# First block of a hybrid decoder layer: expert lists of the first tile published by quarters, its last heads worked off between the first gathers, and norms in two passes

### What is the reference?

```python
def peer(x, w_query, sub_keys, expert_down, expert_up):        # x: 1024 tokens x 1024
    q = (xt @ w_query).reshape(T, 8, 2, 128)
    half_scores = einsum("thpd,pnd->thpn", q, sub_keys)        # 2 x 128 scores per token and head
    half_vals, half_idx = top_k(half_scores, 16)
    cand_scores = half_vals[:, :, 0, :, None] + half_vals[:, :, 1, None, :]
    cand_idx = half_idx[:, :, 0, :, None] * 128 + half_idx[:, :, 1, None, :]
    top_scores, top_pos = top_k(cand_scores, 16)               # 8 heads x 16 experts per token
    experts, gates = take_along_axis(cand_idx, top_pos), softmax(top_scores)
    down, up = take(expert_down, experts), take(expert_up, experts)   # 16384 experts x 1024 each
    act = gelu(einsum("phkd,pd->phk", down, x))
    return einsum("phk,phkd->pd", gates * act, up)

def reference(...):
    ...                                      # window attention and retention, gated and merged
    x = layer_norm(ALPHA * x + merged @ w_out, ln_mix_gain, ln_mix_bias)
    x = layer_norm(ALPHA * x + peer(x, ...), ln_ffn_gain, ln_ffn_bias)
```

### Which lines change?

For block 0 alone, the mixer's parts are put in another order (`FIRST`). After the norm a new part "begin" publishes both tiles' normed rows and lays them out for the dot products. After every two heads there is a pick of a quarter (32) of the expert list, which is dealt out and published by itself, and a softmax and gates for these two heads. The parts up to the gates of the first quarter (`LEAD`) run ahead of everything; the rest (`FOLLOW`, heads 2 to 7) is dealt out over groups 0 to 30. The ranking of tile 1 of block 0 then takes one step every two groups from group 31 (before: every three from group 5), and the mixer of block 1 is spread over groups 36 to 121 (before: 9 to 121). Block 0 is taken out of the loop. In both norms, "subtract mean, times 1/sigma", "times gain", "plus bias" become "subtract mean, times gain" and "times 1/sigma, plus bias". One weight of the effort table goes from 4 to 7.

```diff
+FIRST = PARTS[:PARTS.index(("query", 0))] + [("begin",)] + [
+    p for h in range(PH) for p in [("query", h), ("halves", h)]
+    + ([("gates0", h // 2 - 1)] if h % 2 == 0 and h > 2 else [])
+    + ([("pick", 0, h // 2), ("softmax0", h // 2)] + ([("gates0", 0)] if h == 1 else []) if h % 2 else [])
+] + [("gates0", 3)]
+LEAD = FIRST[:FIRST.index(("gates0", 0)) + 1]
+FOLLOW = FIRST[len(LEAD):]
+FOLLOW_END = 30
+FIRST_TAIL_AT = [FOLLOW_END + 1 + 2 * n for n in range(len(TAIL))]
+FIRST_MIX_START = FOLLOW_END + 6
...
-    ("probs", 1, 1): 4, ("turn", 1, 1): 4, ("x1turn", 0): 5}
+    ("probs", 1, 1): 4, ("turn", 1, 1): 7, ("x1turn", 0): 5}
...
+        def follow(g, mix, done):
+            goal = sum(effort <= FOLLOW_EFFORT[-1] * (g + 1) / (FOLLOW_END + 1) for effort in FOLLOW_EFFORT)
+            while done[0] < goal:
+                next(mix)
+                done[0] += 1
...
-                    if g % TGROUPS == 0:
-                        pool.wait_ge(experts_published, at(b, TILES, t + 1))
+                    if not started(b) and t == 0:
+                        if g % (TGROUPS // 4) == 0:
+                            pool.wait_ge(experts_published, g // (TGROUPS // 4) + 1)
+                    elif g % TGROUPS == 0:
+                        pool.wait_ge(experts_published, at(b, TILES, t + 4))
...
+                if not started(b) and t == 0 and g % (TGROUPS // 4) == 0:
+                    act.wait_ge(gates_dealt, g // (TGROUPS // 4) + 1)
...
-            for _ in mixer(0):
-                pass
-            head(0)
-            with act.Fori(0, BLOCKS - 1) as b:
+            own, own_done = mixer(0, FIRST), [0]
+            for _ in LEAD:
+                next(own)
+            head(0, own, own_done)
+            body(0, mixer(1), own, own_done)
+            head(1)
+            with act.Fori(1, BLOCKS - 1) as b:
...
-                        dve.tensor_scalar(x1n[:, t, :], x1n[:, t, :], mv[:, t, 0:1], rstd[:, t:t + 1],
-                                          ALU.subtract, ALU.mult).then_inc(step, 1)
-                        dve.wait_ge(step, count())
-                        dve.tensor_tensor(x1n[:, t, :], x1n[:, t, :], par[:, R_MG:R_MB], ALU.mult).then_inc(step, 1)
-                        dve.wait_ge(step, count())
-                        dve.tensor_tensor(x1n[:, t, :], x1n[:, t, :], par[:, R_MB:R_FG], ALU.add).then_inc(x1_ready, 1)
+                        dve.scalar_tensor_tensor(out=x1n[:, t, :], in0=x1n[:, t, :], scalar=mv[:, t, 0:1],
+                                                 in1=par[:, R_MG:R_MB], op0=ALU.subtract, op1=ALU.mult).then_inc(step, 1)
+                        dve.wait_ge(step, count())
+                        dve.scalar_tensor_tensor(out=x1n[:, t, :], in0=x1n[:, t, :], scalar=rstd[:, t:t + 1],
+                                                 in1=par[:, R_MB:R_FG], op0=ALU.mult, op1=ALU.add).then_inc(x1_ready, 1)
...
-                        if q == 3:
+                        if q == 3 or parts is FIRST:
                             ins.then_inc(step, 1)
                             dve.wait_ge(step, count())
-                            deal(expert[:, t, :], ranked[:, :]).then_inc(experts_published, 1)
+                            deal(expert[:, t, :], ranked[:, :], slice(q, q + 1) if parts is FIRST else slice(0, 4)).then_inc(experts_published, 1)
+                    elif kind == "begin":
+                        dve.wait_ge(x1_ready, TILES)
+                        publish(b, 0)
+                        publish(b, 1)
+                        dve.wait_ge(published, TILES)
+                        lay(0, 0)
+                        lay(0, PAIR)
+                    elif kind == "softmax0":
+                        heads = slice(2 * pos[0], 2 * pos[0] + 2)
+                        dve.tensor_copy(gsum[:, 0, heads], topv[:, heads, 0]).then_inc(step, 1)
+                        dve.wait_ge(step, count())
+                        dve.tensor_tensor(topv[:, heads, :], topv[:, heads, :], gsum[:, 0, heads].unsqueeze(2).to_broadcast([P, 2, TOPK]),
+                                          ALU.subtract).then_inc(first_diff, 1)
+                    elif kind == "gates0":
...
+                        dve.tensor_tensor(weighed[:, slots].rearrange("p (h k) -> p h k", h=2), topv[:, heads, :],
+                                          gsum[:, 1, heads].unsqueeze(2).to_broadcast([P, 2, TOPK]), ALU.mult).then_inc(step, 1)
+                        dve.wait_ge(step, count())
+                        deal(gate[:, 0, :], weighed[:, :], slice(q, q + 1)).then_inc(gates_dealt, 1)
...
-            def deal(to, table):
+            def deal(to, table, quarters=slice(0, 4)):
                 for c in range(NQ):
                     for s in range(NQ):
-                        ins = dve.tensor_copy(to[quadrant(s)].rearrange("p (u q c) -> p u q c", u=NQ, c=NQ)[:, :, :, c],
-                                              table[quadrant(c)].rearrange("p (u s q) -> p u s q", u=NQ, s=NQ)[:, :, s, :])
+                        ins = dve.tensor_copy(to[quadrant(s)].rearrange("p (u q c) -> p u q c", u=NQ, c=NQ)[:, quarters, :, c],
+                                              table[quadrant(c)].rearrange("p (u s q) -> p u s q", u=NQ, s=NQ)[:, quarters, s, :])
                 return ins
...
                 for g in range(HEAD, GROUPS):
                     dots(b, g)
                     turn_over(b, g, mix is not None)
-                    if g == MIX_START:
+                    if own and g <= FOLLOW_END + 1:
+                        follow(g - 1, own, own_done)
+                    if g == MIX_START and not own:
                         publish(b, 1)
                     if mix:
-                        spread(g - 1, mix, done)
-                    if g in TAIL_AT:
+                        spread(g - 1, mix, done, begin=FIRST_MIX_START if own else MIX_START)
+                    if g in (FIRST_TAIL_AT if own else TAIL_AT):
                         next(tail)
```

More of the change, by code:

```diff
@@ L77 @@
     ("branch", "ret_out", "norm"), 3) | dict.fromkeys(("scores", "halves", "pick"), 2) | {
-    ("probs", 1, 1): 4, ("turn", 1, 1): 4, ("x1turn", 0): 5}
+    ("probs", 1, 1): 4, ("turn", 1, 1): 7, ("x1turn", 0): 5}
 EFFORT = np.cumsum([_EFFORT.get(p, _EFFORT.get(p[0], 1)) for p in PARTS]).tolist()
+FOLLOW_EFFORT = np.cumsum([_EFFORT.get(p[0], 1) for p in FOLLOW]).tolist()
 PAIRS = [p for p in PARTS if p[0] in ("kv", "qa", "qr", "kr", "vr", "gr", "gate", "out", "query")
@@ L230, in build @@
         x1_laid = sem("x1_laid")
+        first_step, first_diff, first_exp = sem("first_step"), sem("first_diff"), sem("first_exp")
+        gates_dealt = sem("gates_dealt")
         out_ready, stored = sem("out_ready"), sem("stored")
@@ L287, in settle, with spread @@
             eng.sem_inc(passed[eng is pool_engine], 1)
-        def spread(g, mix, done, ahead=False):
-            share = EFFORT[-1] * (g - MIX_START + 1) / (MIX_END - MIX_START)
+        def follow(g, mix, done):
[3 more added lines that the diff above has]
+                done[0] += 1
+        def spread(g, mix, done, ahead=False, begin=MIX_START):
+            share = EFFORT[-1] * (g - begin + 1) / (MIX_END - begin)
             goal = sum(effort <= share for effort in EFFORT)
             if ahead:
-                goal = max(goal, min(AHEAD, (g - MIX_START) // 2 + AHEAD + 1))
+                goal = max(goal, min(AHEAD, (g - begin) // 2 + AHEAD + 1))
             while done[0] < goal:
@@ L428, in mixer @@
                         if h == 0 and started(b):
-                            act.wait_ge(experts_published, at(b, TILES, 0))
+                            act.wait_ge(experts_published, at(b, TILES, 3))
                         act.activation(kept_scores[h // 4][:, h % 4].rearrange("p a n -> p (a n)"), bank[:, 2 * NK:], ACT.Copy).then_inc(scores_kept, 1)
@@ L433, in mixer @@
                         copy(queryT[:, :, :].rearrange("p a n -> p (a n)"), (*part, 0), b)
+                    elif kind == "softmax0":
+                        q = pos[0]
+                        act.wait_ge(first_diff, q + 1)
+                        act.activation(topv[:, 2 * q:2 * q + 2, :], topv[:, 2 * q:2 * q + 2, :], ACT.Exp).then_inc(first_exp, 1)
                     elif kind == "softmax":
                         t = pos[0]
-                        act.wait_ge(gdiff_ready, at(b, TILES, t + 1))
+                        act.wait_ge(gdiff_ready, at(b, TILES, t))
                         act.activation(topv[:, :, :], topv[:, :, :], ACT.Exp).then_inc(gexp_done, 1)
@@ L455, in weigh, with head, body @@
                 ins.then_inc(diag_ready, 1)
-            def head(b):
+            def head(b, own=None, own_done=None):
                 for g in range(HEAD):
                     weigh(b, g)
+                    if own:
+                        follow(g, own, own_done)
                 if started(b):
                     store(b - 1, 1)
-            def body(b, mix):
```

(64 more changed lines are left out.)

### What does the profiler show before the change?

One profiled execution on the slowest core, in us unless ns is written; L12 is line 12 of the kernel. 1 busy time (PEld: TensorE's weight loads), 2 busy tenths in 40 slices (PEclk: granted clock), 3 DMA queues, 4 the chain that ended last, 5 costly groups with the idle time before them and its releaser, 6 DMA issues.

```text
span 3274.8 us, 36573 instructions
## 1 busy us (share of the span) xinstructions
PE 2311.4 (71%) x10624; PEld 1255.7 (38%) x10624; DVE 2181.4 (67%) x5201; ACT 807.7 (25%) x2952; POOL 1169.0 (36%) x1028
## 2 busy tenths in 40 slices
PE   8898468778677468788767568788777555455554
PEld 7786324445444135454534135344444201001000
DVE  1316787855578878756477878765567987756444
ACT  1101133322122224322122223422222222222222
POOL 0000333333344434333333434333343444445443
PEclk9998789899888689899888789899988777776777
DMA  4242799999999999999999999999999999999997
GB/s 181 90 156 90 303 416 421 378 421 421 421 417 397 410 401 413 393 421 421 421 419 415 399 411 411 371 421 421 421 420 419 368 422 421 408 417 411 422 421 324
DMA packets 170565, 1238.93 MB, mean 378 GB/s; under 512 B 18928, under 2 KB 19056, under 8 KB 20208
## 3 DMA queue, kind: packets, MB, share of 16 engines
q0 software_dynamic: 147456, 1073.81, 79.5%
q1 hardware_dynamic: 21744, 158.44, 12.1%
q10 hardware_dynamic: 1152, 4.19, 0.3%
HBM read 1232.17 MB, written 4.19 MB: 378 GB/s over the span
## 4 chain that ended last, share of the span: by engine, by line
DMA 37%; PE 26%; DVE 20%; issue 12%; ACT 3%; POOL 1%; DVEq 1%; POOLq 0%; ACTq 0%; SPq 0%
DMA rows<-rows_dram,expert 36%; PE ps L666 10%; PE ps L525 8%; DVE rows L1046 5%; PE ps L520 3%; PE ps L630 2%; POOL rows L344 1%; DVE laid L991 1%; PE ps L617 1%; DVE rest L711 1%; DMA weights<-weights_dram 1%; ACT diag L454 1%; DVE onehot L923 1%; DVE onehot L918 1%; DVE part_e L925 1%
## 5 line engine op out<-in xcount | busy, mean ns | idle before, releaser
L344 POOL DMA_INDIRECT rows<-rows_dram,expert x1024 | 1168.8, 1141 | 2071.1 <-PE ps L666 1452.5
L1046 DVE CUSTOM_DVE_ANT_0 rows<-rows,laid 128x1024 f32<-128x1024 f32 x1024 | 1225.9, 1224 | 728.4 <-DMA rows<-rows_dram,expert 696.5
L666 PE MATMUL ps<-rows,diag 128*32 128x512 f32 x4096 | 1098.3, 755 | 740.4 <-ACT diag L454 740.0
L666 PEld LDWEIGHTS ps<-rows,diag 128*32 128x32 f32 x4096 | 208.2, 126 | 1486.5 <-ACT diag L454 1042.2
L525 PE MATMUL ps<-xT,weights 128*128 128x256 f32 x2880 | 663.8, 390 | 27.1 <-DMA weights<-weights_dram 11.3
L525 PEld LDWEIGHTS ps<-xT,weights 128*128 128x128 f32 x2880 | 555.5, 195 | 182.9 <-issue 84.0
L444 ACT ACTIVATE hact<-hdot 128x2 f32<-128x2 f32 x512 | 104.1, 203 | 2010.9 <-DVE hdot L1046 2010.4
L454 ACT ACTIVATE diag<-const,hact 128x32 f32<-128x32 f32 x1024 | 272.8, 313 | 47.8 <-PE ps L666 31.0
L447 ACT ACTIVATE hact<-hact,gate 128x1 f32<-128x1 f32 x1024 | 245.6, 287 | 16.8
L630 PE MATMUL ps<-weights,merged 128*128 128x128 f32 x1024 | 127.0, 289 | 17.1 <-DVE merged L854 17.1
L520 PEld LDWEIGHTS ps<-weights,xT 128*128 128x128 f32 x1152 | 132.2, 194 | 11.5 <-issue 11.3
(11 more groups left out here) (140 smaller groups left out, 1385.0 us busy)
## 6 DMA issues: line engine op xcount, KB each, us to landing
weights<-weights_dram SPq DMA_DIRECT2D x140, 1024.0 KB
rows<-rows_dram,expert POOLq DMA_INDIRECT x1024, 16.3
xT<-xT_dram SPq DMA_DIRECT2D x4, 1024.0 KB, 6.8
x1n<-xn_dram SPq DMA_DIRECT2D x4, 1024.0 KB, 13.7
out_dram<-x ACTq DMA_DIRECT2D x8, 512.0 KB, 7.8
par<-par_dram SPq DMA_DIRECT2D x1, 2308.0 KB, 15.3
const<-const_dram SPq DMA_DIRECT2D x1, 730.0 KB, 8.4
keys<-keys_dram SPq DMA_DIRECT2D x1, 128.0 KB, 15.1
```

The costliest lines, as they stand in the source:

```text
L344: pool.indirect_dma_start(out=rows[:, buf].rearrange("p a d -> p (a d)"), out_offset=None, in_=rows_d, in_offset=bass.IndirectOffsetOnAxis ...
L666: last = pe.matmul(acc[quadrant((s0 + i) % NQ), t, n * 512:n * 512 + 512], diag[:, g % 2, i, :], rows[:, buffer(g, i), 1, n * 512:n * 512 ...
L1046: ins = dve.tensor_tensor_reduce(rows[:, buf, 0, :], rows[:, buf, 0, :], laid[:, first + i, :], 1.0, 0.0, ALU.mult, ALU.add, hdot[:, g % D ...
```

### How long did it take before?

| what | before |
|---|---|
| median of 3 runs | 3275.71 us (3274.26 to 3276.27) |
| the profiled execution's own time | 3276.73 us |
| its span in the trace | 3274.8 us |
| PE (TensorE matmul) busy | 2311.4 us (71%) |
| DVE (VectorE) busy | 2181.4 us (67%) |
| POOL (GpSimd) busy | 1169.0 us (36%) |
| ACT (ScalarE) busy | 807.7 us (25%) |
| moved by DMA | 1238.93 MB, mean 378 GB/s |
| chain that ended last | DMA 37%, PE 26%, DVE 20%, issue 12%, ACT 3% |

### What happened to the run time?

The kernel now needs 0.61% less time.

The changed kernel took 3256.09 us (median of 4 runs, 3251.01 to 3256.52) against 3275.99 us of the kernel before: a ratio of 0.9939, 95% interval 0.9927 to 0.9952, so 16 to 24 us faster. A second comparison gave 3254.13 against 3274.57 us, 0.9940 (0.9926 to 0.9953). All ratios and intervals here leave out one execution, of the kernel with early release and rows laid out ahead, which took 3475.6 us at a granted clock of 0.622 where all others had 0.84 to 0.86.

The account below looks back on a forecast made before the run. DMA engines were taken to bound the kernel once gathers run. Filled idle time 40 us, slow start 2 and norms 2 gain 44 us; less 18 us, 26 saved: 3249 us, 8 times in 10 between 3228 and 3268.

Parts of the forecast that it names:

- idle DMA time is filled, 40 us: Before the first gather, queues mostly idle while VectorE ranks heads 2 to 7: 0.71 of 57 us filled, 40 us.
- the first gather, 57 us earlier: Block 0's start: the first quarter's experts, picked at 292.2 us and dealt, release the first gather at about 296 us.
- the slow start of 352 to 400 us: Stretch where DMA was 0.92 busy: perhaps 2 us given back, since the tokens are laid out beforehand.
- the norms save 2 us: Both norms: 0.8 us saved a tile, 2 us in all on the path.
- 18 us are lost to starved gathers: Beside block 0's gathers and where block 1's mixer is squeezed from 112 groups into 85: 18 us charged.
- VectorE's shortage is the reason for the loss: Tile 1's ranking in 27 groups: VectorE needs 140 us, gathers last 135; block 1's mixer needs some 20 more.
- the kernel could become slower, 3287 us: Through all of block 0, VectorE and TensorE in fixed order hold buffers up: 55 us lost, not 18; slower, chance 0.06.

Follow-up runs that it names:

- early release and rows laid out ahead: Kernel before, with block 0's first-tile expert quarters published as picked and tile 0's rows published and laid out right after the norm: 3272.31 us, 0.9989.
- the later schedule alone: Kernel before, with block 0's tail and block 1's mixer moved as in the change, effort weight 7, nothing published early: 3289.86 us, 1.0040.

### Why was the prediction right, and where its sum was off?

The forecast was 3249 us, 3228 to 3268, faster; measured were 3256.09 us, 20 us saved where 26 were forecast. The main cause is that VectorE's first dot product in the first block came 71 us earlier (299.7 instead of 370.8 us), with the ranking of heads 2 to 7 put behind it, between the groups. So the ring of ten buffers began to turn over at 310.2 instead of 379.0 us (the eleventh gather), and the DMA engines, which bound the kernel from there on, worked through a stretch in which they had idled: 1.00 busy from 295 to 352 us instead of 0.29. At 360 us the changed kernel had moved 17.6 MB more (180 against 131 GB/s over 360 us), 42 us at 421 GB/s; the profiled spans differ by 21.8 us in the end.

The Trainium skill, "Perfetto Trace Analysis", section "Optimization Strategy", says that where the most-contended engine changes over time, interleaving the regimes may help. This trace agrees: a stretch with VectorE 0.82 busy and DMA 0.29 was laid beside one with DMA at 1.0.

Point by point:

- That idle DMA time is filled, 40 us, and not the 57 us by which the first gather was to move (59.5 us measured). This was the right size: 42 us at 360 us.
- That the first gather, 57 us earlier, is what releases the time. This names the wrong event. With the quarters published early and nothing else changed, the first gather came 57 us earlier all the same, and the kernel was 3 to 10 us slower: after ten gathers the ring was full, the DMA share fell to 0 (360 to 380 us), and the eleventh gather came at 387.9 instead of 379.0 us. With the rows laid out ahead as well, the eleventh came at 375.0 us, and the time fell by 11 us (10 by the ratios) to 3272.31 us. The 40 us were only to be had because the change also moves laying out (11.2 us) into VectorE's idle time and the ranking of six heads behind the first dots.
- That the slow start of 352 to 400 us gives 2 us back. Wrong in sign: the DMA share there was 0.85 against 0.92. VectorE bunched a ranked head and the second quarter's pick between 357 and 373 us, ScalarE stood 14.9 us for the exponential behind it, and GpSimd waited 17.5 us for a buffer. That is read from the trace, and no run took it apart.
- That the norms save 2 us. Two passes alone saved 3 us by the medians and 4.6 by the ratio (1.3 to 7.5). A norm's last passes took 1.29 + 1.28 us instead of 0.81 + 1.23 + 1.22.
- That 18 us are lost to starved gathers. This is the term that was mis-sized. The lead in bytes fell from 42 us at 360 us to 16 us at 760 us and 11 us at 1200 us (331 against 327 GB/s), 31 us in all. Then some 10 us came back, for which the sum had no term, so that the net loss of 20 us lies near the forecast 18 partly by luck. The norms account for little of what came back: with them alone the lead was 3 us at 1200 us and 4.3 us in the end. The kernel with the later schedule alone, which keeps the old norms, also got some 7 us back (20 us behind at 1200 us, 13.0 us at the end). It shares with the change one weight of the effort table, 7 instead of 4, which shifts the mixer's steps among the groups in every block; that weight wasn't tried apart, so what it is worth stays open.
- That VectorE's shortage is the reason for the loss. Only in part. The largest single piece, 14 us of lead between 500 and 560 us, is for the most part TensorE's order: the schedule starts the mixer of block 1 with three parts at once, 21 us of projections in a row, and no sum frees a buffer meanwhile. With these parts two groups apart on TensorE, and VectorE's work the same, the DMA share of 500 to 550 us went from 0.78 to 1.01, 11 of the 14 us were kept (a lead of 32 instead of 21 us at 560 us), and the time went to 3246.24 us, 9 us less than the change by the ratios (0.9912 against 0.9940, with intervals that only just miss each other). The later, denser schedule put on the kernel before, with nothing published early, cost 14.5 us (9 to 17 by the interval), first by that same block of projections with VectorE at 37 of 50 us, then in a stretch with VectorE at 47 of 50 us. There VectorE may well be what is short; it wasn't tried apart.
- That the kernel could become slower, 3287 us, if engines in fixed order held up buffers. The mechanism is real, and the later schedule alone came to 3289.86 us; but beside the early start it took back about half of the lead, 20 of 42 us, not all.

The sum by the runs: 0.61% saved by the change, of which 0.14% by the norms; the later schedule alone, with the effort weight of 7 in it, costs 0.40%. If the parts add up, which wasn't measured, the early dots with their interleaved ranking are worth 0.61 - 0.14 + 0.40 = 0.87%, 28 us.

### What carries over to other kernels?

Where a ring of buffers feeds a kernel that DMA bounds, look for the first transfer that needs a freed buffer (here the eleventh gather), and not for the first transfer: publishing indices earlier gained nothing here until the consumer started earlier too. When work is then dealt out between the groups, keep each engine's unbroken piece shorter than what the ring holds (ten gathers of 1.05 MB, 25 us at 421 GB/s) less the lag that the consumer has already; 21 us in a row cost 9 us here. That bound is reckoned from this one case; no other length was tried. The bytes moved since the start, compared between two traces at a few times, show at once where a lead is won and where it is given back.

### What did the runs show of the hardware that I had not expected?

- A pass over 128 x 1024 float32 on VectorE with two full tensors in took 1.28 us with a scalar operation beside it and 1.23 us without, while the pass with one tensor and two scalars took 0.81 us. Three passes into two therefore saved 0.7 us of 3.3, not a third.
- Dealing out a quarter of the list took 2.86 us for 16 copies of 32x8, where all of it had taken 3.20 us for 16 copies of 32x32: four times the elements cost 12% more time, so in these two sizes the number of copies sets most of it. Four quarters cost 8.2 us more than one whole, which is nearly all of the 8.9 us by which the first dot product came later when the quarters were published early and nothing else was changed.
- In the stretches in which gathers of 8 KB rows kept the queues full, these moved 421 to 422 GB/s. The Trainium skill, "DMA: Bandwidth & Descriptors", section "Bandwidth", gives 425 GB/s for a 16 MB transfer with one core; this case agrees within 1%.
